# Squares added on VectorE before TensorE's statistics, first statistics inside a chunk, and the gate's row as two fp32r products

## What was changed

`token_stats` for kv, q and ctx gets one tile in place of 4, 4 and 2; VectorE adds the tiles before. `residual_stats` takes one tile for out1 and dn1c (`DIRECT`) in place of four, and three for out2 and dn2c: `fold_sums` adds the two tiles of the sum, `add_final` the last two tiles of squares. The statistics of the norm "mix" move from behind chunk 5 to behind tile 0 of chunk 6. The gate's row `fl` is split into two fp32r rows (`flr`), which are multiplied by an fp32r one-hot column (`pick`).

```diff
         gm, _ = keep("gm", [P, 3, KT])
+        pick, _ = keep("pick", [P, HEADS], F32R)
         att, _ = keep("att", [P, 3, 2 * HEADS])
...
         fl = at("fl", [P, 3, N1], F32, o)
+        flr = at("flr", [P, 2, N1], F32R, o + 4 * N1)
         p1 = at("p1", [P, 2, 2, N1], F32, o_work)
...
         csq_ready, csq_added = sem("csq_ready"), sem("csq_added")
+        kvsq_added, qsq_added = sem("kvsq_added"), sem("qsq_added")
         cxn_ready, cx_hi, cx_done = sem("cxn_ready"), sem("cx_hi"), sem("cx_done")
...
-        SUMS, ADD0, n_sum = {}, {}, 0
+        SUMS, ADD0, n_sum, n_add = {}, {}, 0, 0
         for name in ("out1", "dn1c", "out2", "dn2c"):
-            SUMS[name], ADD0[name] = n_sum, n_sum
+            SUMS[name], ADD0[name] = n_sum, n_add
             n_sum += LY[name].its * LY[name].halves + 1
+            n_add += LY[name].its * LY[name].halves + 2 + 2 * (name in DIRECT)
...
             act.activation(fl[0:HEADS, 1, :], fl[0:HEADS, 2, :], ACT.Ln, bias=1.0).then_inc(f_act, 1)
+            act.activation(pick[0:HEADS, :], ident[0:HEADS, 0:HEADS], ACT.Copy)
...
                 prepare(LY["q1"], 0, n // 4, n % 4, n % 4 + 1)
+                if n == 9:
+                    act.wait_ge(f_dve, 5)
+                    act.activation(flr[0:HEADS, 0, :], fl[0:HEADS, 2, :], ACT.Copy).then_inc(f_act, 1)
                 if n % 2 == 0 and n < 12:
...
                     act.wait_ge(ctx_in, 16 * (it + 7))
-                    act.wait_ge(csq_added, it + 7)
+                    act.wait_ge(csq_added, it + 8)
                     act.activation(csq[:, 0, :], cx[:, bass.ds(it + 12, 1), :].rearrange("p a n -> p (a n)"), ACT.Square,
...
-            def piece(ly, it, hf, j, n, xs, x_ready=None, width=HW, first_bank=None, turn=None, col0=0, used=True):
+            def piece(ly, it, hf, j, n, xs, x_ready=None, width=HW, first_bank=None, turn=None, col0=0, used=True,
+                      between=None):
...
                         ins.then_inc(tile0_done, 1)
+                    if t == 0 and between is not None:
+                        between()
                 if used:
...
                 kinds = [(ssum, sqb, 0)] + ([(gsum, gsqb, 2)] if gain else [])
-                pe.wait_ge(sum_added, ADD0[name] + halves + 1)
+                last = 0 if name in DIRECT else 2
+                pe.wait_ge(sum_added, ADD0[name] + halves + 4 - last)
                 pe.wait_ge(std_ready, NTH[norm])
-                for i in range(4):
-                    if i >= 2:
-                        pe.wait_ge(sum_sq, SUMS[name] + halves + i - 1)
+                for i in range(last + 1):
+                    if i >= 1:
+                        pe.wait_ge(sum_sq, SUMS[name] + halves + i)
                     for total, part, c0 in kinds:
-                        x = total[:, i, :] if i < 2 else part[:, 1, i - 2, :]
+                        x = total[:, 0, :] if i < 1 else part[:, 1, i - 1, :]
                         for th in range(2):
                             ins = pe.matmul(ps[:, 4 + c0 + th, 0:1], x[:, th * P:th * P + P], mean[:, 0:1],
-                                            start=i == 0, stop=i == 3)
+                                            start=i == 0, stop=i == last)
                 ins.then_inc(stat_ready, 1)
+
+            def mix_stats():
+                pe.wait_ge(tables_in, 32)
+                pe.wait_ge(sq_added, 4)
+                token_stats("mix", [z[:, k, :] for k in range(2)])
...
                 piece(LY["kv1"], 0, hf, j, N1, lambda kt: (xs1[:, kt, 0, :], xs1[:, kt, 1, :]),
-                      (lambda kt: (mix_lo, kt + 1)) if hf < 2 else None, turn=turn)
+                      (lambda kt: (mix_lo, kt + 1)) if hf < 2 else None, turn=turn, between=mix_stats if turn == 6 else None)
...
                     kv_piece(hf, j, turn)
-                if turn == 5:
-                    pe.wait_ge(tables_in, 32)
-                    pe.wait_ge(sq_added, 4)
-                    token_stats("mix", [z[:, k, :] for k in range(2)])
                 if turn == 6:
...
             def scores(hd):
-                pick = ident[0:HEADS, hd:hd + 1]
+                row = pick[0:HEADS, hd:hd + 1].to_broadcast([HEADS, P])
+                if hd == 0:
+                    pe.wait_ge(f_dve, 6)
                 pe.wait_ge(bank_free, LY["q1"].tbase + 4 + hd + 1)
...
                     pe.matmul(s, z[:, 16 + hd, q0:q0 + P], z[:, hd, :], start=True, stop=False)
-                    pe.matmul(s, pick.to_broadcast([HEADS, P]), fl[0:HEADS, 2, :], start=False, stop=True)\
-                      .then_inc(s_ready, 1)
+                    pe.matmul(s, row, flr[0:HEADS, 0, :], start=False, stop=False)
+                    pe.matmul(s, row, flr[0:HEADS, 1, :], start=False, stop=True).then_inc(s_ready, 1)
...
                 if part == "a":
-                    pe.wait_ge(csq_added, 10 + 1)
-                    token_stats("ctx", [csum[:, k, :] for k in range(2)])
+                    pe.wait_ge(csq_added, 10 + 2)
+                    token_stats("ctx", [csum[:, 0, :]])
...
                 if (it, hf) == (0, 0):
-                    pe.wait_ge(kvsq_ready, 1)
-                    token_stats("kv", [kvsq[:, k, :] for k in range(4)])
+                    pe.wait_ge(kvsq_added, 2)
+                    token_stats("kv", [kvsq[:, 0, :]])
                 if (it, hf) == (0, 1):
...
                 if (it, hf) == (1, 0):
-                    pe.wait_ge(qsq_ready, 1)
-                    token_stats("q", [sq[:, 1, k * NX:k * NX + NX] for k in range(4)], 7)
+                    pe.wait_ge(qsq_added, 2)
+                    token_stats("q", [sq[:, 1, 0:NX]], 7)
                 if (it, hf) == (1, 1):
...
                         forget_gate()
+                    if (hf, j) == (2, 2):
+                        dve.wait_ge(f_act, 4)
+                        dve.tensor_tensor(flr[0:HEADS, 1, :], fl[0:HEADS, 2, :], flr[0:HEADS, 0, :].bitcast(F32), ALU.subtract)\
+                           .then_inc(f_dve, 1)
                     if (hf, j) == (3, 1):
...
                         if final_half(ly, it, hf):
+                            if sums:
+                                fold_sums()
                             add_direct(it, hf, last_chunk(ly, it, hf))
...
                                     plain_lo(n)
-                            prepare(ly, it, hf, ly.c - 1)
+                                prepare(ly, it, hf, ly.c - 1)
+                            if ly.name in DIRECT:
+                                add_final()
+                            if ly.name != "out1":
+                                prepare(ly, it, hf, ly.c - 1)
                             continue
...
                     dve.tensor_tensor(ssum[:, :, :], ssum[:, :, :], sqb[:, slot, :, :], ALU.add).then_inc(sum_added, 1)
+
+                def fold_sums():
+
+                    dve.wait_ge(sum_added, ADD0[ly.name] + halves + 1)
+                    if gsums:
+                        dve.tensor_tensor(gsum[:, 0, :], gsum[:, 0, :], gsum[:, 1, :], ALU.add)
+                    dve.tensor_tensor(ssum[:, 0, :], ssum[:, 0, :], ssum[:, 1, :], ALU.add).then_inc(sum_added, 1)
+
+                def add_final():
+
+                    for t in range(2):
+                        dve.wait_ge(sum_added, ADD0[ly.name] + halves + 2 + t)
+                        dve.wait_ge(sum_sq, SUMS[ly.name] + halves + 1 + t)
+                        if gsums:
+                            dve.tensor_tensor(gsum[:, 0, :], gsum[:, 0, :], gsqb[:, 1, t, :], ALU.add)
+                        dve.tensor_tensor(ssum[:, 0, :], ssum[:, 0, :], sqb[:, 1, t, :], ALU.add).then_inc(sum_added, 1)
...
                 if hf == 1:
-                    dve.wait_ge(csq_added, it + 7)
+                    dve.wait_ge(csq_added, it + 8)
                     dve.wait_ge(csq_ready, it + 7)
...
             gated1("a", add_ctx)
+            dve.wait_ge(csq_added, 7)
+            dve.tensor_tensor(csum[:, 0, :], csum[:, 0, :], csum[:, 1, :], ALU.add).then_inc(csq_added, 1)
             residual(LY["dn1a"], after=add_ctx_tile)
...
                         prepare(ly, it, hf, 0, ly.c - 1)
+                        if ly.name == "kr":
+                            dve.wait_ge(kvsq_ready, 1)
+                            dve.tensor_tensor(kvsq[:, 0:2, :], kvsq[:, 0:2, :], kvsq[:, 2:4, :], ALU.add).then_inc(kvsq_added, 1)
+                            dve.wait_ge(kvsq_added, 1)
+                            dve.tensor_tensor(kvsq[:, 0, :], kvsq[:, 0, :], kvsq[:, 1, :], ALU.add).then_inc(kvsq_added, 1)
                         dve.wait_ge(chunk_used, last_chunk(ly, it, hf) + 5)
...
                         token_inv("q")
-                    prepare(ly, it, hf, 1)
+                    prepare(ly, it, hf, 1, 3)
+                    if (it, hf) == (1, 0):
+                        dve.wait_ge(qsq_ready, 1)
+                        dve.tensor_tensor(sq[:, 1, 0:2 * NX], sq[:, 1, 0:2 * NX], sq[:, 1, 2 * NX:4 * NX], ALU.add).then_inc(qsq_added, 1)
```

(3 more changed lines are left out.)

## The computation

```python
def rmsnorm(x, g):                       # every norm of both blocks has this form
    return x * rsqrt(mean(x * x, axis=-1) + EPS) * g

def first_block(x, ...):                 # 16 meta tokens are put in front: 272 rows
    h = concatenate([m, x], axis=1)
    h = h + hybrid_mixer(rmsnorm(h, norm_mix), ...)      # q, k, v, gates, conv, then w_out
    h = h + swiglu(rmsnorm(h, norm_ffn), w_gate, w_up, w_down)
    return rmsnorm(h, final_norm)[:, 16:]

def forgetting_attention(q, k, v, log_f):        # 8 heads of 128
    c = cumsum(log_f)                            # the gate
    s = q @ k.T * scale + c[:, None] - c[None, :]        # -c[None, :] is the gate's row
    return softmax(where(causal, s, NEG)) @ v

def second_block(x, c, ctx, ...):
    h  = rmsnorm_2(x,   g_attn) * (1 + sc1) + sh1
    hc = rmsnorm_2(ctx, g_attn) * (1 + csc1) + csh1
    cq, ckv, kr, qn, kn, vn, f = split(h @ w_in)         # the same of hc @ w_in
    # latents: q = rmsnorm_2(cq, g_q) @ w_uq ; kv = rmsnorm_2(ckv, g_kv) @ w_ukv, for x and ctx
    x = x + gt1 * (concat(mla, neighborhood, fourier) @ w_out)
    h2 = rmsnorm_2(x, g_ffn) * (1 + sc2) + sh2
    x = x + gt2 * conv_ffn(h2, ...)
    return rmsnorm_2(x, g_final)
```

## The kernel as it stood

| | before |
|---|---|
| time, median of 3 runs | 2422.19 us (2420.62 to 2424.07) |
| profiled execution | 2424.31 us, its span 2422.5 us |
| TensorE products (PE) busy | 2402.8 us, 99%, 14862 records |
| weight loads (PEld) | 2141.9 us, 88% |
| VectorE (DVE) | 1774.8 us, 73%, 2871 |
| ScalarE (ACT) | 1163.7 us, 48%, 1672 |
| granted TensorE clock, mean | 0.994 of full speed |
| HBM read | 505.44 MB, 210 GB/s |

### Its profile

How to read it: one execution, slowest core, us unless ns; L and a number is a source line. 1 busy time by engine, 2 the same in 40 slices (tenths; PEclk the granted TensorE clock), 3 DMA queues, 4 the chain that set the end, 5 groups by cost and what they waited for, 6 DMA issues and landing times.

```text
span 2422.5 us, 42167 instructions
## 1 busy us (share of the span) xinstructions
PE 2402.8 (99%) x14862; PEld 2141.9 (88%) x14862; DVE 1774.8 (73%) x2871; ACT 1163.7 (48%) x1672; POOL 0.2 (0%) x4
## 2 busy tenths in 40 slices
PE   9999999999999999999999999999999999999998
PEld 9998899988888888889988988788888888888887
DVE  6676678798878888889786745467776577766775
ACT  6444445555445554445532333455655444444453
POOL 0000000000000000000000000000000000000000
PEclk9999999999999999999999999999999999999999
DMA  7775566588778886787566722054555555555553
GB/s 279 274 277 182 184 227 237 181 281 297 262 246 279 285 280 228 268 278 251 192 217 240 242 79 87 18 191 148 190 183 193 188 182 184 194 187 185 187 189 132
DMA packets 142934, 509.00 MB, mean 210 GB/s; under 512 B 15856, under 2 KB 19440, under 8 KB 142448
## 3 DMA queue, kind: packets, MB, share of 16 engines
q1 hardware_dynamic: 142832, 507.60, 61.3%
HBM read 505.44 MB, written 2.10 MB: 210 GB/s over the span
## 4 chain that ended last, share of the span: by engine, by line
PE 97%; DVE 2%; ACT 1%; issue 0%; DMA 0%; SPq 0%; DVEq 0%; ACTq 0%
PE ps L1094 42%; PE ps L1096 21%; PE ps L1117 8%; PE ps L1118 8%; PE ps L1119 8%; PE ps L1458 1%; PE ps L1093 1%; PE ps L1141 1%; PE ps L1143 1%; PE ps L1142 1%; PE ps L1476 1%; PE ps L1280 0%; PE ps L1262 0%; PE ps L1467 0%; ACT hi L578 0%
## 5 line engine op out<-in xcount | busy, mean ns | idle before, releaser
L1632 DVE TENSOR_TENSOR lo<-raw,hi 128x1024 fp32r<-128x1024 f32 x753 | 914.8, 1222 | 439.5 <-ACT hi L578 437.3
L578 ACT ACTIVATE hi<-raw 128x1024 fp32r<-128x1024 f32 x753 | 794.4, 1059 | 793.4 <-PE ps L1096 465.5
L1094 PE MATMUL ps<-hs,hi 128*128 128x512 f32 x2880 | 1004.7, 395 | 2.1 <-DVE hs L1707 1.8
L1096 PE MATMUL ps<-hs,lo 128*128 128x256 f32 x2700 | 765.3, 283 | 0.0
L1094 PEld LDWEIGHTS ps<-hs,hi 128*128 128x128 f32 x2880 | 531.5, 189 | 112.6 <-issue 2.7
L1096 PEld LDWEIGHTS ps<-hs,lo 128*128 128x128 f32 x2700 | 510.8, 189 | 8.0
L1094 PE MATMUL ps<-hid,hi 128*128 128x512 f32 x1192 | 413.6, 394 | 0.0
L1096 PE MATMUL ps<-hid,lo 128*128 128x256 f32 x1114 | 315.0, 283 | 0.0
L1094 PEld LDWEIGHTS ps<-hid,hi 128*128 128x128 f32 x1192 | 218.9, 188 | 44.7
L1657 DVE SCALAR_TENSOR_TENSOR wm<-wm,cbx 128x1024 f32<-128x1024 f32 x192 | 233.9, 1219 | 2.8 <-DMA wm<-in_mod_stream 2.7
L1117 PE MATMUL ps<-xs,hi 128*128 128x258 f32 (+2 forms) x776 | 225.8, 291 | 0.4 <-DVE lo L1632 0.4
(11 more groups left out here) (327 smaller groups left out, 2973.3 us busy)
## 6 DMA issues: line engine op xcount, KB each, us to landing
raw<-in_stream SPq DMA_DIRECT2D x753, 512.0 KB, 4.2
wm<-in_mod_stream SPq DMA_DIRECT2D x192, 512.0 KB, 4.6
h<-in_tokens SPq DMA_DIRECT2D x3, 544.0 KB, 8.9
cx<-in_ctx_tokens SPq DMA_DIRECT2D x6, 256.0 KB, 5.8
out_tokens<-h SPq DMA_DIRECT2D x3, 512.0 KB, 3.0
cbx<-in_c_rows SPq DMA_DIRECT2D x1, 1024.0 KB, 9.2
cbc<-in_c_rows SPq DMA_DIRECT2D x1, 1024.0 KB, 5.5
na<-in_na_bias SPq DMA_DIRECT2D x1, 1024.0 KB, 5.1
```

The source lines that it names most:

```text
L578: act.activation(hi[:, slot, :], raw[:, slot, :], ACT.Copy).then_inc(hi_done, 1)
L1094: ins = pe.matmul(both, hi[:, slot, w], pair, start=kt == 0, stop=kt == last_k)
L1096: ins = pe.matmul(ps[:, bank, 0:NX], lo[:, slot, w], x_hi, start=False, stop=False)
L1632: dve.tensor_tensor(lo[:, slot, :], raw[:, slot, :], hi[:, slot, :].bitcast(F32), ALU.subtract)\
```

## A guess before measuring

TensorE, busy 99% of the span, was taken to bound the kernel. Terms in us: 8.2 (records) + 0.4 (late residuals) + 3.5 (gate's row) + 0.3 (first statistics) - 1.0 (new waits) = 11.4, so 2411.0 us, range 2407.5 to 2415.5.

## Measured

Change in run time: -0.27%.

| | before | after |
|---|---|---|
| time, median of 10 runs each | 2423.49 us (2420.62 to 2425.27) | 2416.72 us (2413.61 to 2419.56) |
| ratio | | 0.9973, 95% interval 0.9965 to 0.9982 |
| span of the profiled execution | 2422.5 us | 2415.6 us |

A forecast was written before the change was run, and what follows sets the result against it.

The forecast's parts named there:

- Worth of a statistics record, 0.108 us: On TensorE, each one-column statistics record removed saves 0.108 us, as 32 in a row took 3.46 us.
- the clock stood in it only as a rival, as a loss: Rival: breaks in TensorE's stream lower the granted clock for a while; 15 us lost in all would give 2426 us.
- The gate's row as fp32r products, 3.5 us: Gate's row: 32 f32 records hold the stream 0.23 us each, fp32r replacements 0.12, saving 3.5 us.
- "The additions fit in VectorE's gaps", 1 us for new waits: VectorE's additions, 0.69 us per 512 elements, fit its idle gaps; 1 us taken off for new short waits.
- its 0.4 us: Late residuals out2 and dn2c: four records fewer each, counted 0.2 us each, 0.4 us together.
- The forecast's rival of a VectorE that runs in order: Rival: VectorE waits for ScalarE's squares, delaying weight splits some 2.5 us at six places; 15 us in all gives 2426.
- The first statistics moved into the chunk, 0.3 us gained: First statistics moved behind tile 0 of the next chunk: their 0.9 us wait goes, 0.3 us counted as gained.
- 76 records: Records removed at kv, q, ctx, first residual and dn1c: 24 + 12 + 4 + 12 + 24, worth 8.2 us.

## Looking back

### Why the forecast of 11.4 us was wrong by 4.6

The main cause of the measured 6.8 us is that TensorE, which bounds the kernel at 99% busy, has 84 one-column statistics records fewer and a cheaper gate's row. The change with only its statistics parts, all addresses as before, took 2416.6 us against 2422.8. With only kv's records put back, 32 in place of 8, the time rose by 4.0 us. The fp32r row shortened the stretch of the score products from 121.0 to 117.8 us. The main cause of the shortfall is new waits of TensorE for additions on VectorE, the largest 2.1 us at the q statistics: with all old addresses the changed kernel took 2415.2 us, and 2410.6 when the q statistics were also issued one chunk later and the first statistics stood in their old place, of which the second brought nothing (a wait of 1.75 us in place of 1.9). That is some 12 us below the kernel before, about the 11.4 of the forecast, but not by the forecast's sum: its clock gain of 3.4 us (below) was not in the sum.

**Worth of a statistics record, 0.108 us: right, and incomplete.** With 24 records put back at kv, the stretch from these statistics to those of q grew by 5.8 us: 2.6 for the records, the rest with a granted clock of 0.74 over 13 us. The kernel before had such losses behind dn1c's and kv's statistics, 0.79 over 8 us or 1.7 us each, and the changed one has 1.00 in both. In the kernel before with 64 unused bytes the clock fell behind dn1c's row and not behind kv's, so the loss doesn't come every time. The Trainium skill, page "TensorE: Matmul & The Clock Gate", section "HAM oscillation — how this bites in real kernels", prices a stretch at 1.2 GHz at half its length. By that rule, the trace agrees: 0.74 over 13 us is 6.8 us at half speed, priced 3.4 us, and 5.8 - 2.6 = 3.2 were measured. The forecast had missed this gain; the clock stood in it only as a rival, as a loss.

**The gate's row as fp32r products, 3.5 us: right in kind, 3.2 measured.**

**"The additions fit in VectorE's gaps", 1 us for new waits: wrong, the step that failed first.** In the changed kernel these waits are 2.1 us (q), 1.2 us (dn1c's last sum) and 0.5 us (late squares, which the forecast had allowed for in its 0.4 us). VectorE had the idle time, 74% busy, but took its instructions in program order: the q additions stood behind the third chunk's split and behind a 1.2 us product of the modulation vector. The split waited 1.6 us for ScalarE's rounding, and that 1.8 us for TensorE. The q additions began at 1332.88 and ended at 1334.02 us, while TensorE stood idle from 1331.97. Idle time was counted, and the place in the queue wasn't. At q the twelve records saved, 1.3 us, are less than the wait. In three of five traces with this wait the clock fell to 0.79 over 8 us behind it, 1.7 us more. That can account for most of what the removal gave beyond the wait (4.7 us in the medians, 2.8 in the two traces), and isn't shown one by one. The forecast's rival of a VectorE that runs in order had the right cause the other way round: it expected the additions to delay the splits, by 15 us in all, and here a split delayed the additions.

**The first statistics moved into the chunk, 0.3 us gained: wrong.** The 0.85 us wait for the sum of squares went, and a wait of 1.8 us for the next chunk's split came. That split stands behind the same sums in VectorE's queue; before, the statistics products had run while that split was made (27.48 to 28.69 us, beside the splits from 27.26 on). In the profiled run the clock around it was lower too, 0.79 against 0.89 over 16 us, but the same order with all tiles at their old addresses had 1.00, so the order is not shown to set it. With the statistics moved back, at the old addresses, TensorE waited 1.75 us for the sum, so neither order was shown to be better; this part stays open.

**What the forecast didn't name at all: addresses.** The new tile of 64 bytes, rounded up, moved all tiles behind it. In 600 us of untouched wide products TensorE did 3405 instead of 3425 products, in 30 us of dn1c's narrow ones 267 instead of 255. With that tile in unused padding both paces were back (3423 and 256), and the time was 2415.2 instead of 2416.7 us, a difference that lies within the intervals. In the kernel before, 64 unused bytes alone cost 2.9 us (ratio 1.0012, 1.0003 to 1.0021). One more spare tile in the changed kernel, 128 bytes in all, gave 2422.95 us and no gain at all.

The sum for the two profiled executions, in us; the spans differ by 6.9:

| term | us |
|---|---|
| 76 records, the late eight beyond their waits, the row: 8.2 + 0.4 + 3.2 | -11.8 |
| new waits at q, dn1c, first statistics: 2.1 + 1.2 + 1.8 - 0.85 | +4.2 |
| clock behind dn1c and kv | -3.4 |
| clock at the first statistics, 3.4 - 1.8 | +1.6 |
| clock around out2 (window of 40 us at 0.91 against 0.87) | -1.6 |
| wait for a split behind out2, 1.2 instead of 0.3, when that clock is higher | +0.9 |
| addresses: the change against itself at the old ones, from the first scores (166.2 and 163.5 us) to the last statistics (2402.59 and 2397.25), 2.6, less the 0.4 by which dn1c's wait is longer there (1.2 against 0.8), counted above | +2.2 |
| sum | -7.9 |

The 1.0 us that is left is not explained. The two clock terms at the first statistics and around out2 belong to these two executions: other traces with the change have 1.00 and 0.87 there in place of 0.79 and 0.91.

### What to carry to other kernels

When work is moved to an engine with idle time, find the instructions that stand before it in that engine's queue and what each waits for; a share of idle time does not say that the result comes in time, and issuing the consumer one chunk later can take the wait away, as at q. Declare small new tiles where they move nothing, in padding or at the end, and look at the pace of untouched stages before explaining a time. A block of tiny products on TensorE costs more than its records when the clock falls behind it, so shorten it; whether splitting it helps wasn't tried.

### What the runs showed of the hardware that was not expected

- **The pace of products depends on where the tiles lie.** Moving the activations by 64 bytes changed 600 us of wide products from 3425 to 3407 (0.5%) and 30 us of narrow ones from 255 to 267 (5% the other way); by 128 bytes the counts were 3403 and 253. The Trainium skill, "TensorE: Matmul & The Clock Gate", section "Wait — 56ns, not 53.3ns?", gives start to start of back-to-back products at 2.4 GHz as columns over 2.4 GHz plus 2.5 ns: 325 ns for a pair of 512 and 256 columns, an estimate from that page. The trace has 2 x 600 / 3425 = 350 ns at one set of addresses and 352 ns at the other, so the measurement decides, and it depends on the place. Which operand's address it is stays open.
- **The clock fell at four of five rows of 32 one-column records, with TensorE never idle**: to 0.79 over 8 us behind both rows of the kernel before, to 0.57 over 8 us at dn1c's row with 64 unused bytes, and to 0.74 over 13 us with kv's tiles put back. Behind kv's row with the 64 unused bytes it stayed at 1.00, and so it did behind every row of eight records at dn1c (six traces) and at kv (five traces), where eight records took 0.95 us.
- **At full clock and with equal addresses the streams repeat to within two products**: 3425, 3423, 3423, 3423 and 3423 products in the same 600 us of five kernels. Shifts of 0.1% in the pace can be read from one trace, where ten timed runs leave an interval of 0.17% in width.
